# Four raw-weight buffers for the paired SwiGLU products of an encoder step, with four small reorderings around them

**Profile.** The page is one execution under the profiler, slowest core; times in us unless marked ns, Lnnn a source line. Parts: engine busy times, 40 slices in busy tenths (PEclk is TensorE's granted clock), DMA queues, the critical chain, the costliest instruction groups (busy, mean ns, idle before and its releaser), DMA issues.

```text
span 2559.6 us, 40246 instructions
## 1 busy us (share of the span) xinstructions
PE 2437.2 (95%) x16095; PEld 2207.8 (86%) x16095; DVE 1047.2 (41%) x1981; ACT 1030.1 (40%) x1877; POOL 1358.8 (53%) x878
## 2 busy tenths in 40 slices
PE   8999999999999999998999999999899997988997
PEld 8888889889999999986889878888579897988997
DVE  1000003265800004377443889993545245342323
ACT  4333333433333334455353523332654445444341
POOL 4776665534666665422344767766106254646463
PEclk9999999999999999998999999999999998999999
DMA  4444532443232232533122233333302222423232
GB/s 148 119 117 122 159 91 80 138 148 101 83 97 86 87 87 80 152 91 121 38 67 67 75 90 108 108 91 99 131 34 71 62 59 75 120 78 107 75 100 68
DMA packets 425664, 245.01 MB, mean 96 GB/s; under 512 B 23008, under 2 KB 415328, under 8 KB 424720
## 3 DMA queue, kind: packets, MB, share of 16 engines
q1 hardware_dynamic: 389712, 197.88, 27.0%
q10 hardware_dynamic: 33200, 32.56, 4.0%
q0 software_dynamic: 2576, 12.07, 1.2%
HBM read 218.79 MB, written 21.74 MB: 94 GB/s over the span
## 4 chain that ended last, share of the span: by engine, by line
PE 74%; DVE 6%; POOL 6%; ACT 5%; DMA 4%; issue 3%; ACTq 0%; DVEq 0%; SPq 0%; POOLq 0%
PE LIN L984 66%; DMA WRAW<-in_ffn_up 3%; POOL WL L2504 2%; PE TR L1328 1%; POOL WL L2510 1%; PE LIN L1061 1%; ACT WH L1380 1%; PE TR L1037 1%; POOL FP L2525 1%; POOL XL L2587 1%; ACT PR L1915 1%; PE LIN L1276 1%; ACT PT L1940 1%; PE TR L1138 1%; DVE SC L2115 1%
## 5 line engine op out<-in xcount | busy, mean ns | idle before, releaser
L2504 POOL TENSOR_TENSOR WL<-WRAW,WH 128x1024 fp32r<-128x1024 f32 (+1 forms) x342 | 802.5, 2349 | 457.2 <-ACT WH L1380 452.1
L984 PE MATMUL LIN<-XH,WH 128*128 128x256 f32 (+3 forms) x2456 | 721.2, 325 | 21.1 <-DVE Y L2183 6.4
L984 PE MATMUL LIN<-XH,WL 128*128 128x256 f32 (+3 forms) x2456 | 713.8, 322 | 0.0
L984 PE MATMUL LIN<-XL,WH 128*128 128x256 f32 (+3 forms) x2456 | 713.4, 322 | 0.0
L984 PEld LDWEIGHTS LIN<-XH,WH 128*128 128x128 f32 (+1 forms) x2456 | 438.8, 189 | 62.0 <-issue 19.7
L984 PE MATMUL LIN<-HH,WH 128*128 128x256 f32 (+2 forms) x1632 | 466.4, 308 | 8.3 <-POOL HL L2530 7.1
L984 PEld LDWEIGHTS LIN<-XL,WH 128*128 128x128 f32 (+1 forms) x2456 | 438.4, 189 | 33.9
L984 PEld LDWEIGHTS LIN<-XH,WL 128*128 128x128 f32 (+1 forms) x2456 | 436.7, 189 | 33.8
L984 PE MATMUL LIN<-HL,WH 128*128 128x256 f32 (+2 forms) x1632 | 463.3, 306 | 0.0
L984 PE MATMUL LIN<-HH,WL 128*128 128x256 f32 (+2 forms) x1632 | 462.8, 306 | 0.0
L1380 ACT ACTIVATE WH<-WRAW 128x1024 fp32r<-128x1024 f32 (+2 forms) x346 | 355.7, 1030 | 130.3 <-DMA WRAW<-in_ffn_gate 30.7
(11 more groups left out here) (239 smaller groups left out, 3154.9 us busy)
## 6 DMA issues: line engine op xcount, KB each, us to landing
WRAW<-in_ffn_gate SPq DMA_DIRECT2D x88, 512.0 KB, 3.8
WRAW<-in_ffn_up SPq DMA_DIRECT2D x88, 512.0 KB, 3.8
WRAW<-in_ffn_down SPq DMA_DIRECT2D x64, 512.0 KB, 3.7
WRAW<-in_w_mix_in SPq DMA_DIRECT2D x44, 512.0 KB, 3.8
WRAW<-in_ffn_down SPq DMA_DIRECT2D x32, 384.0 KB, 3.3
WRAW<-in_w_mix_out SPq DMA_DIRECT2D x16, 512.0 KB, 3.6
WRAW<-in_w_mem_q SPq DMA_DIRECT2D x16, 512.0 KB, 3.6
WRAW<-in_w_mem_o SPq DMA_DIRECT2D x16, 512.0 KB, 3.6
```

The source lines that it names most:

```text
L984: last = pe.matmul(LIN[0:pr.rows, pr.slot, out:out + w], wt[:, SLOT[pr.tile], c, 0:pr.rows], x[:, c, col:col + w], start=(c == 0 and wt is ...
L2504: pool.tensor_tensor(WL[:, SLOT[n], 0:nk, 0:width], WRAW[:, n % 2, 0:nk, 0:width], WH[:, SLOT[n], 0:nk, 0:width].bitcast(F32), ALU.subtrac ...
```

**Old kernel.**

| | us |
| --- | --- |
| median of 3 runs (lowest, highest) | 2558.52 (2554.87, 2562.17) |
| the profiled execution | 2561.5 |
| its span in the profile | 2559.6 |
| busy PE, PEld, POOL, DVE, ACT | 2437.2, 2207.8, 1358.8, 1047.2, 1030.1 |
| granted TensorE clock over the span | 0.985 of full speed |

**Reference program.**

```
x <- LN4(alpha*x + 0.5*SwiGLU_2(x))
def _swiglu(x, w_gate, w_up, w_down):
    return (jax.nn.silu(x @ w_gate) * (x @ w_up)) @ w_down
# w_gate, w_up: 1024 x 2816, w_down: 2816 x 1024, all float32
```

**Modification.** It has five parts, all of them in SwiGLU 2 of group 1. (1) Raw tiles of pairs lie in four buffers: pairs with an even number in the two of `WRAW`, pairs with an odd number in the two of a new tensor `WRAWX`, which lies where the prompt's index keys, the queries of group 1 and first scores were; its first load waits for the end of the memory sub-layer's last product. Plain tiles stay in `WRAW`. (2) In a pair, ACT copies `PB` ahead of `hidden_high`. (3) The four high and low parts of the token sums are made one each at products 4 to 7. (4) At the last pair of a part POOL splits two of the following tiles, multiplies, and splits the other two. (5) `("gains",)` moves from the middle of q0 to the middle of q3, and the buffers `YT` and `YOUT` move within SBUF.

```diff
         if folded(2, g):
             ffn[RING].mid.append(("fold sums",))
-            ffn[RING + 1].end.append(("fold highs", 0))
-            ffn[RING + 2].end.append(("fold highs", 2))
+            for k in range(4):
+                ffn[RING + k].end.append(("fold part", k))
...
-            ffn[2 * RING].mid.append(("gains",))
+            if folded(2, g):
+                [pr for pr in ffn if isinstance(pr, Pair) and pr.part == 0][-1].mid.append(("gains",))
+            else:
+                ffn[2 * RING].mid.append(("gains",))
...
+def raw_places():
+    place, turn, before, held, times = {}, {}, {}, [None] * 4, [0] * 4
+    for k in range(NT):
+        at_ = k % 2 + (2 * (IN_PAIR[k].q % 2) if k in IN_PAIR else 0)
+        times[at_] += 1
+        place[k], turn[k], before[k], held[at_] = at_, times[at_], held[at_], k
+    return place, turn, before
...
-        YT = place("YT", [P, 2, KD, P], F32, r_sc)
-        YOUT = place("YOUT", [P, 2, D], F32, r_sc + 8192)
+        r_yt = r_sc + SCORE_COLS * 4 - 16384
...
+        WRAWX = place("WRAWX", [P, 2, KD, P], F32, r_kip)
...
-                if n >= 2 and n - 2 in IN_PAIR:
-                    two = IN_PAIR[n - 2]
+                before = RAW_BEFORE[n]
+                if before in IN_PAIR:
+                    two = IN_PAIR[before]
                     sp.wait_ge(sum_ready, 4 * two.q + 4)
-                    sp.wait_ge(plain_lo, 3 * two.q + (2 if n - 2 == two.tile else 3))
+                    sp.wait_ge(plain_lo, 3 * two.q + (2 if before == two.tile else 3))
...
+                if RAW_AT[n] >= 2 and (n < 4 or n - 4 not in IN_PAIR):
+                    sp.wait_ge(product, [pr for pr in PLAN.products if pr.name == "memo"][-1].p + 1)
...
                 act.activation(PA[:, 0, 0:w], chain, ACT.Copy).then_inc(part_copied, 1)
+                act.wait_ge(part_done, 7 * q + 2)
+                act.activation(PB[:, 0:w], sum_bank(w), ACT.Copy, scale=0.5).then_inc(part_copied, 1)
                 if isinstance(two.before[0], Pair):
                     hidden_high(two.before[0])
-                act.wait_ge(part_done, 7 * q + 2)
-                act.activation(PB[:, 0:w], sum_bank(w), ACT.Copy, scale=0.5).then_inc(part_copied, 1)
...
-                    for s in range(3):
+                    for s in range(2):
                         split_lo(follower(two, s))
                     multiply(two)
                     hidden_low(two)
-                    split_lo(follower(two, 3))
+                    for s in range(2, 4):
+                        split_lo(follower(two, s))
```

More of the change, by code:

```diff
@@ L580, in encoder_step @@
         MVS = place("MVS", [P, 2, D], F32, r_sc + 8192)
[L581 to L582 removed]
+        r_yt = r_sc + SCORE_COLS * 4 - 16384
+        assert r_kip + 8192 <= r_yt
+        YT = place("YT", [P, 2, KD, P], F32, r_yt)
+        YOUT = place("YOUT", [P, 2, D], F32, r_yt + 8192)
         r_a = region(8704)
@@ L770, in folded_weight, with raw @@
             return TR[:, k // 2, 512 * (k % 2):512 * (k % 2) + 512]
+        def raw(n):
+            return (WRAW if RAW_AT[n] < 2 else WRAWX)[:, RAW_AT[n] % 2, :, :]
         def raw_part(two, up, half):
-            return WRAW[:, (two.tile + up) % 2, 4 * half:4 * half + 4, :]
+            return raw(two.tile + up)[:, 4 * half:4 * half + 4, :]
         def raw_here(engine, n):
-            engine.wait_ge(raw_loaded[n % 2], (n // 2) * 16 + 16)
+            engine.wait_ge(raw_loaded[RAW_AT[n]], 16 * RAW_TURN[n])
         def block_free(engine, two, i):
@@ L862, in _ @@
             for n, (name, c0, width, row, nk) in enumerate(PLAN.weights):
-                if n >= 2 and n - 2 in IN_PAIR:
-                    two = IN_PAIR[n - 2]
+                before = RAW_BEFORE[n]
+                if before in IN_PAIR:
+                    two = IN_PAIR[before]
                     sp.wait_ge(sum_ready, 4 * two.q + 4)
-                    sp.wait_ge(plain_lo, 3 * two.q + (2 if n - 2 == two.tile else 3))
[L867 to L870, removed]
+                    sp.wait_ge(plain_lo, 3 * two.q + (2 if before == two.tile else 3))
+                elif before is not None:
+                    sp.wait_ge(lo_split, COUNT[before])
+                if RAW_AT[n] >= 2 and (n < 4 or n - 4 not in IN_PAIR):
+                    sp.wait_ge(product, [pr for pr in PLAN.products if pr.name == "memo"][-1].p + 1)
+                sp.dma_start(raw(n)[:, 0:nk, 0:width], weight[name][:, row:row + nk, c0:c0 + width])\
+                    .then_inc(raw_loaded[RAW_AT[n]], 16)
             for k, t in enumerate(FINAL):
@@ L1740, in take_up @@
                         load_y(t + 2)
-                elif kind == "fold highs":
-                    w = current[0].cols // 2
-                    for k in range(what[0], what[0] + 2):
-                        act.wait_ge(fold_summed, 4 * FOLDED.index((2, current[0].index)) + k + 1)
-                        act.activation(TH[:, k, :, 0:w], TF[:, k, :, 0:w], ACT.Copy).then_inc(fold_hi, 1)
+                elif kind == "fold part":
+                    w, k = current[0].cols // 2, what[0]
+                    act.wait_ge(fold_summed, 4 * FOLDED.index((2, current[0].index)) + k + 1)
+                    act.activation(TH[:, k, :, 0:w], TF[:, k, :, 0:w], ACT.Copy).then_inc(fold_hi, 1)
                 elif kind == "scale":
@@ L2091, in fold_lows @@
                 dve.wait_ge(fold_summed, k0 + 4)
-                for k in range(first, first + 2):
-                    dve.wait_ge(fold_hi, k0 + k + 1)
-                    dve.tensor_tensor(TL[:, k, :, 0:w], TF[:, k, :, 0:w], TH[:, k, :, 0:w].bitcast(F32), ALU.subtract)\
-                        .then_inc(fold_lo, 1)
+                dve.wait_ge(fold_hi, k0 + k + 1)
+                dve.tensor_tensor(TL[:, k, :, 0:w], TF[:, k, :, 0:w], TH[:, k, :, 0:w].bitcast(F32), ALU.subtract)\
+                    .then_inc(fold_lo, 1)
             lows = [0]
@@ L2324, in take_up @@
                     fold_tokens()
-                elif kind == "fold highs":
-                    fold_lows(*what)
+                elif kind == "fold part":
+                    fold_low(*what)
                 elif kind == "select":
```

11 lines of the change are left out of this document (6 added, 5 removed).

**Predicted.** A circle through two raw buffers was taken to bound the pairs, 2.0 us longer than PE's work. Gains 26.0 + 9.4 + 5.8 + 2.7 = 43.9 us took 2561.5 to 2517.6, less 3.0 for the median: 2514.5 us, range 2505 to 2528.

**After the run.** Faster: a run takes 1.6% less time than it did.

The changed kernel takes 2518.59 us (median of 4 runs, 2517.38 to 2521.31), the kernel before 2559.85 (4 runs): a ratio of 0.9843, 95% interval 0.9826 to 0.986. The forecast was 2514.5. The profiled execution of the change takes 2518.34 us, with a span of 2516.5.

What follows compares the result with a forecast made beforehand.

Steps and rivals of the forecast that it cites:

- The load as the bound of the pairs: Parts 1 and 2: a circle through two raw buffers, 12.56 us against PE's 10.54; four buffers gain 26.0 us.
- I leave 0.1 us for each of the 14 pairs, 1.5 us: Pairs of parts 1 and 2: excess over PE's pace expected to remain, bounds 0 and 4 us.
- Rival 2: L2014 is held for a whole POOL instruction, P6 0.8 us late in 15 pairs, 12 us: 2526; chance 0.10.
- The signs: No up-tile wait; part 1 pairs 85 to 87 us, part 2 64 to 66; chain through PE; L2014 near 1.0.
- Part 0, 9.4 us: Pairs of part 0: 9.0 us gained in q0 and 0.4 in q1 to q3, bounds 7.4 to 10.2.
- The load's 5.0: q0 of part 0: P6's wait for q1's late up tile goes, 5.0 us.
- the clock's 2.2: q0 of part 0: PE's lower clock after P6's gap, 2.16 us lost, goes too.
- The 0.6 kept for each of q1 to q3: Part 0: excess that stays because ACT scales two residual rows between pairs, 1.8 us in all.
- the 0.8 for the gains' issues at q3: Part 0: cost of four gains' issues moved in front of q3's copy, 0 to 2.8 us, taken as 0.8.
- Downs: 2.7 and 5.8 forecast: Down products behind parts 0 and 1: earlier POOL splits gain 2.7 (-3 to 4.7) and 5.8 us (4 to 6.1).
- The 2.0 kept for a late third tile in part 0: Down products of part 0: 2.0 us reserved in case the third tile's load, meeting the gains' 2 MB, is late.
- 3, 4 and 5: Rivals: 3 another circle, 2528, chance 0.05; 4 loads start as today, 2550 to 2558, 0.03; 5 transfers land late, 2566, 0.02.

Runs made afterwards that it cites:

- The reorderings alone: The change with two raw buffers by turns, as before, all reorderings kept: 2550.3 us, ratio 0.997 to the kernel before.
- the buffers alone: Four raw buffers as in the change, its four reorderings undone: 2530.03 us, ratio 0.9888 to the kernel before.
- the sums early: The change with VectorE's weight sums 1 and 2 of the following pair ahead of its wait for the token sum: 2510.34 us, repeated beside the change 2512.89.
- the PSUM input: The change with each pair's first weight sum reading one input from PSUM, a timing-only run with wrong weights: 2513.66 us, ratio 0.9827.
- experiment 4: Two kernels against the change: four raw buffers with the reorderings undone, 2530.03 us; two raw buffers with the reorderings kept, 2550.3 us.
- experiment 3: The change with VectorE's weight sums 1 and 2 ahead of its token-sum wait in pairs 0 to 7 only: 2515.31 us, ratio 0.9827.

**Why the prediction held, and where it failed.**

The time, 2518.59, lies 4 us above the forecast of 2514.5 and inside the range. By its own execution the change was to take 2517.6 us and took 2518.34. That this is so near is luck: the stage gave 39.0 us where the sum has 43.9; 3.4 us came from the earlier start of the stage, which was no term, and 0.7 from behind it. The last step, 3.0 us down from the profiled execution to the median, did not hold either: the change's median lies 0.25 us above its profiled execution.

- **The load as the bound of the pairs: right.** The reorderings alone leave the pairs of part 1 at 101.6 us, the buffers alone bring them to 88.3. The pairs of parts 1 and 2 gained 21.5 of the 26.0 us forecast.
- **"I leave 0.1 us for each of the 14 pairs, 1.5 us": the step that failed.** The pairs took 153.5 us, where the sums early and the PSUM input reach 147.9: the collision costs 5.6 us. By the text's own count the residue over 14 x 10.54 is 5.9 us, against 1.5 forecast and bounds of 0 to 4. The place was named (L2014 beside L2510), the size was not: the text let L2510 start some 0.5 us before L2056, so that P6 would be free 2.6 us behind L2056, just below its turn at 2.7. It started 0.07 after, since GpSimd works without a gap through five instructions, each delayed in turn by the late sum. With the text's own terms, 1.36 + 0.55 + 1.22 = 3.13 us; measured 3.14 (2272.92 to 2276.06). The working was right and one start was assumed, which is fixed by the circle itself.
- **Rival 2 (the port, 0.8 us a pair, 12 us in all, 2526): its mechanism decides, its price was too high.** It had a chance of 0.10, and by the mechanism it, and not the forecast, came true. It let both instructions start together and P6 be free after 3.5 us. P6 was free after 3.14, and the pitch became 11.15 us, 0.6 above 10.54, in ten pairs and not in 15. Nor was the sum held for the whole of GpSimd's instruction: it ended 0.56 us behind it, where alone it lasts 0.70.
- **The signs.** The wait for the load is gone, the clock is 1.00, the pairs of part 2 (65.59 us) and the downs are as said. The pairs of part 1 take 87.87 us, above the 85 to 87; in the steady pairs L2040 lasts 1.41 to 1.56 us, not near 1.0; and the chain from 2222 to 2311 us does not run through PE alone, L2040 has 10.3% of it and L2042 4.7%. PE's wait for L2087 without a load ahead is the sign of rival 2; it stands in ten of 14 pairs, at 0.3 us in brackets and 0.6 by the pitch.
- **Part 0, 9.4 us: measured 8.5.** The load's 5.0 and the clock's 2.2 came, though not by the buffers alone: the reorderings with two buffers also take q0's wait away (experiment 4). The first pair's P2 comes 6.64 us after P0, was 7.70: 1.06 instead of 1.8. The gains' place gave 1.05. The token parts' place cost 1.0: the text moved one copy from ahead of `FG` to ahead of `PA` as if the two places weighed the same, but what it gave at `FG` went into a collision that I had not looked for. The 0.6 kept for each of q1 to q3 stands as 0.58, 0.64 and 0.64 us of wait in brackets, 0.92 by the pitch (11.46 us); the 0.8 for the gains' issues at q3 was not paid, and the two errors nearly cancel. The cause given for the 0.6, the scaling, does not carry it alone (last section).
- **Downs: 2.7 and 5.8 forecast, 3.4 and 5.7 measured**, PE waits 0.36 us in part 0, none in part 1. The 2.0 kept for a late third tile in part 0 was mostly not paid; GpSimd's place alone carries it, as forecast.
- **Other rivals.** None of 3, 4 and 5 shows: every wait for a load in the pairs went, and with it all signs of transfers that land late. The two that are left stand in the downs, before the first sum of a part's first pair (at 2214.64 and 2344.60 us).

**What to carry to other kernels.**

When a wait is removed, the instructions that it kept apart meet: lay the queues of the two engines over each other at the new pitch, and count the engine's whole unbroken run ahead of the meeting place, instead of giving it a start by eye. An instruction of VectorE with two SBUF inputs is better put where GpSimd can afford to lose, or given one input from PSUM; here moving two sums into idle time ahead of them gave 7.4 us by the stretches and 5.6 by the medians. Look for the same pair of engines at each place to which work is spread, for there a move that looks free may cost as much as another gains.

**What the runs showed that I had not expected.**

- The collision steers itself: three pairs after an undisturbed start the sum lasts 1.06, 1.53 and 1.56 us and stays there, whatever came before.
- Which of the two loses follows here from which starts first: the sum that starts 0.39 us behind GpSimd takes 1.46 instead of 0.71 us and GpSimd its 1.29; the sum that starts 0.13 us ahead takes 0.75 and GpSimd's product 1.84 instead of 1.35. With work of VectorE ahead and behind, both lost (1.78 and 1.79 us).
- In part 0 of experiment 3, where the sums are early, the pairs take 46.78 us and the third products' three waits of 0.6 us for ScalarE are gone; I had put them down to the scaling, which is still there (1.22 us behind the first two pairs). The place of the sums was all that moved, so the scaling alone does not make the waits. In the change's part 0 the first sums last 0.92 to 0.98 us, so the collision can be only a part of it; the shares were not measured apart.
- Not tried: the token parts in their old place together with the sums early, which by the stretches (47.6 against 48.6 us) could give 1 us more.
